# The expert layers' second matrix turned round: its rows stationary, the products moving, gathered rows summed in SBUF

## The chip, the core and the metric

The kernel runs on one core of a Trainium2 chip. It is one launch. The metric is the device time of one execution in microseconds (us), the median of several. All times of the trace are counted from the start of the profiled span, and all of them come from one profiled execution.

## The reference, cut to what matters

The model has two layers. Each has a mixer (layer 0 convolution and gating, layer 1 a short convolution) and then a PEER block, a mixer over 128 x 128 = 16384 single-neuron experts. Width is 1024, 512 positions, 8 heads with 16 experts each. The part that the change touches is the PEER block:

```
q = h @ wq; s1, i1 = top16(q1 @ keys1); s2, i2 = top16(q2 @ keys2)
best, j = top16(s1 + s2);  e = i1[..] * 128 + i2[..]
gate = softmax(best)
act  = gelu(einsum("thkd,td->thk", u_tab[e], h))
out  = einsum("thk,thkd->td", gate * act, v_tab[e])
x    = x + g2 * out
```

Everything is float32. The next step is an RMS norm of x: the mean of squares over the 1024 channels.

## The kernel before, in words

Activations lie transposed: x, h_hi and h_lo are [128 channels, 8 blocks, 512 positions]. Each float32 matmul is done as three on a faster format: a rounded high part and the rest as low part, hi x hi, hi x lo and lo x hi. The stream of 512 KB weight tiles goes through a ring of four (`w_raw`). ScalarE rounds each tile (`w_hi`, two buffers and `w_hi_first`), VectorE or GpSimd (POOL in the profile) subtracts (`w_lo`), TensorE multiplies. All engines are written by hand in order, with counting semaphores; nothing schedules them.

The PEER block treats positions in two ways. For the first 128 positions the 128 chosen experts' rows are fetched with indirect DMAs and multiplied on VectorE. For the other 384 positions both tables are streamed as a whole (128 tiles each) and the gates are zero where an expert was not chosen:

- The first table ("u", lines 1596 to 1606): rows of the table stationary, h moving, 384 columns, 24 matmuls a tile. ScalarE applies gelu and stores the activations in DRAM. Between them come the top-16 searches, one-hot gates and the dots of the first block's rows.
- The second table ("v", `accumulate`, lines 1639 to 1668): for each of 128 tiles VectorE multiplies activations by gates (`gated`, L1189), ScalarE rounds the product to h_hi (`prod_hi`, L675), VectorE makes the low part (`prod_lo`, L1197) and `w_lo` (`w_low`, L1203). TensorE accumulates over all 128 tiles into six PSUM banks, 3 position blocks x 2 halves of the 1024 channels, with a product block stationary and 512 columns of the table moving. Beside it VectorE adds one fetched row a tile for the first 128 positions (`axpy`, L1240) into `rows`, the two PSUM banks 6 and 7. `two_ahead` keeps VectorE two tiles ahead, so after the low parts of the last tile it has three row sums left.

At the end of a layer's second table the result lies position by position. ScalarE copies the six banks to SBUF (`v_out`, L769), VectorE the row sum (L1257), TensorE transposes 8 x 4 blocks (L1676), and VectorE updates x with eight operations (L1261). ScalarE squares x (L618), POOL adds four of the squares (L513), TensorE sums the rest and these over the channels with a matrix of ones (L1556, L1558), and the root and the norm follow. In layer 0 a projection comes next; ScalarE rounds its second tile ahead of the squares (`make_hi`, L602), and POOL makes its low part (`make_lo`, L467) ahead of the additions. Its first tile is rounded when the last but one tile of the second table is done.

SP issues the streamed loads in program order, and between them loads of modulation rows into a ring of four, the third of which is the last third of `oh_words`.

Of the kernel before, what the change touches and what calls it, by code (L numbers as in the profile page):

```python
# [27 lines left out]
ALU = mybir.AluOpType  # L28
# [3 lines left out]
P = 128  # L32
D = 1024
KC = D // P
# [106 lines left out]
def build(nc, stream, u_rows, mod_rows, x_in, c_in, cols_in, sk_in, ws_in, bs_in, out, act_dram, gate_dram, x_dram):  # L141
    with ExitStack() as ctx:
# [134 lines left out]
        v_out = part(12288, TB, D)  # L277

        def u_row(n):
# [13 lines left out]
                 "c_ready mod_ready hi_ready lo_ready tile_done bank_done evac hh_ready hl_ready x_ready "  # L293
# [4 lines left out]
                 "g_head tap_diag tap_mm x_st x_ld half0 half1 back sq_sum sq_pool oh_cmp c_col_ready shift_mm").split()  # L298
# [16 lines left out]
        def out_bank(m, n):  # L315

            return 2 * ((m + 1) % DB) + n

        BACK_BANK = [2, 4, 0, 6, 3, 1, 7, 2]
# [33 lines left out]
        def _(sp):  # L353
# [43 lines left out]
            for l in range(2):  # L397
# [190 lines left out]
        def _(act):  # L588
# [69 lines left out]
            def peer_act(l):  # L658
# [215 lines left out]
        def _(dve):  # L874
# [118 lines left out]
            def peer_dve(l):  # L993
# [234 lines left out]
                def axpy(n, at=0):  # L1228
# [5 lines left out]
                    else:  # L1234
                        weight = dots[:, n:n + 1]
                        if n == 0:
                            V.tensor_scalar(rows[:], v_row_ring[:, s, :], weight, None, ALU.mult).then_inc(S["axpy"], 1)
# [16 lines left out]
                dve.wait_ge(S["axpy"], (l + 1) * SLOTS)  # L1254
                for n in range(2):
                    half = slice(n * 512, (n + 1) * 512)
                    V.tensor_copy(v_out[:, 0, half], rows[:, half]).then_inc(S[f"half{n}"], 1)  # L1257
# [201 lines left out]
        def _(pe):  # L1459
# [109 lines left out]
            def peer_pe(l):  # L1569
# [69 lines left out]
                def accumulate(grp, s, start, stop):  # L1639
# [4 lines left out]
                    if stop:  # L1644
                        order = [(m, n) for n in range(2) for m in range(DB)]
# [183 lines left out]
```

## Time and profile before

| | us |
|---|---|
| median of three runs | 2869.28 (2867.5 to 2869.56) |
| the profiled execution: its time | 2869.78 |
| its span in the trace | 2867.5 |
| TensorE busy | 2821.7 |
| VectorE busy | 2306.5 |
| ScalarE busy | 1213.5 |
| GpSimd busy | 1199.4 |

The span has two long stages a layer. The first table is streamed from about 327 to 909 us in layer 0, the second from 909 to 1433, and in layer 1 they end at 2322 and 2845. Busy times are sums of the records of an engine that do not count twice what overlaps; a matmul's record includes the time in which it drains, so the step from the start of one to the start of the next is what it costs. The remaining time is the mixers, the retrieval and the norms.

### The profile page before, as it was taken

The page shows a single profiled execution, that of the slowest core. Times are in us where ns is not written, and L with a number is a line of the kernel's source. Part 1 is how long each engine was busy: PE and PEld are TensorE (multiplying, and loading weights), DVE is VectorE, ACT ScalarE, POOL GpSimd, SP SyncE. Part 2 cuts the span into 40 slices and gives each one's busy share as a digit, 9 for nine tenths or more (in the row PEclk, how much of TensorE's full clock was granted, in tenths as well). Part 3 has the DMA queues.
Part 4 walks back from the last instruction along what each step waited for, and adds up shares of the span by engine and source line. Part 5 has one row for each costly group of instructions (what it writes and reads, how often), then busy time and mean ns, then how long its engine had stood idle before and what let it go on. Part 6 is the DMA issues. An engine that isn't in the chain of part 4 may idle for free.

```text
span 2867.5 us, 46518 instructions
## 1 busy us (share of the span) xinstructions
PE 2821.7 (98%) x15014; PEld 2493.2 (87%) x15014; DVE 2306.5 (80%) x4275; ACT 1213.5 (42%) x1602; POOL 1199.4 (42%) x790
## 2 busy tenths in 40 slices
PE   7999999999999999999999999999999999999998
PEld 5767999999999888888878789999999988888886
DVE  6995799989994888888864608999899758888887
ACT  3443433346663333333332424333566533333333
POOL 2623488873235222222134345888622442222221
PEclk8999999999999999999999999999999999999999
DMA  6347588899999999999945234988999999999996
GB/s 270 140 145 257 194 282 283 294 323 359 365 375 367 355 352 354 355 355 352 350 152 171 79 104 156 315 284 294 325 376 371 363 371 351 353 354 354 350 355 215
DMA packets 362280, 847.47 MB, mean 296 GB/s; under 512 B 31136, under 2 KB 193056, under 8 KB 361504
## 3 DMA queue, kind: packets, MB, share of 16 engines
q1 hardware_dynamic: 238736, 477.96, 47.8%
q0 software_dynamic: 73728, 268.47, 25.9%
q10 hardware_dynamic: 49680, 99.27, 9.0%
q8 instruction: 80, 1.31, 0.2%
q14 instruction: 56, 0.46, 0.1%
HBM read 740.19 MB, written 105.38 MB: 295 GB/s over the span
## 4 chain that ended last, share of the span: by engine, by line
PE 90%; DVE 6%; ACT 1%; DMA 1%; issue 1%; ACTq 0%; SPq 0%; POOL 0%; DVEq 0%
PE bank L1603 12%; PE bank L1605 12%; PE bank L1604 12%; PE bank L1654 12%; PE bank L1655 12%; PE bank L1656 12%; PE bank L1476 4%; PE bank L1478 4%; PE bank L1477 4%; PE bank L1624 3%; DVE rows L1334 2%; PE bank L1581 1%; DVE shared L928 1%; DMA shared<-mod_rows 1%; PE bank L1492 0%
## 5 line engine op out<-in xcount | busy, mean ns | idle before, releaser
L602 ACT ACTIVATE w_hi<-w_raw 128x1024 fp32r<-128x1024 f32 x342 | 361.8, 1059 | 667.8 <-PE bank L1656 656.4
L1654 PE MATMUL bank<-w_hi,h_hi 128*128 128x512 f32 x1536 | 597.7, 389 | 0.7 <-DVE h_lo L1197 0.7
L1655 PE MATMUL bank<-w_hi,h_lo 128*128 128x512 f32 x1536 | 597.6, 389 | 0.0
L1656 PE MATMUL bank<-w_lo,h_hi 128*128 128x512 f32 x1536 | 597.6, 389 | 0.0
L543 POOL DMA_INDIRECT shared<-stream,v_idx x256 | 248.2, 970 | 761.5 <-DVE rows L1240 734.2
L1203 DVE TENSOR_TENSOR w_lo<-w_raw,w_hi 128x1024 fp32r<-128x1024 f32 x256 | 313.6, 1225 | 190.3 <-ACT w_hi L602 190.2
L1603 PE MATMUL bank<-h_hi,w_hi 128*128 128x384 f32 x1376 | 465.5, 338 | 0.0
L1605 PE MATMUL bank<-h_lo,w_hi 128*128 128x384 f32 x1376 | 460.1, 334 | 0.0
L1604 PE MATMUL bank<-h_hi,w_lo 128*128 128x384 f32 x1376 | 459.8, 334 | 0.0
L1654 PEld LDWEIGHTS bank<-w_hi,h_hi 128*128 128x128 f32 x1536 | 288.3, 188 | 61.3 <-issue 1.5
L1656 PEld LDWEIGHTS bank<-w_lo,h_hi 128*128 128x128 f32 x1536 | 288.3, 188 | 60.0
L1655 PEld LDWEIGHTS bank<-w_hi,h_lo 128*128 128x128 f32 x1536 | 288.3, 188 | 59.7
L467 POOL TENSOR_TENSOR w_lo<-w_raw,w_hi 128x1024 fp32r<-128x1024 f32 x82 | 196.9, 2402 | 315.7 <-ACT w_hi L602 274.3
L1240 DVE SCALAR_TENSOR_TENSOR rows<-shared,dots,rows 128x1024 f32<-128x1024 f32 x254 | 325.3, 1281 | 0.4
L563 POOL TENSOR_TENSOR w_lo<-w_raw,w_hi 128x1024 fp32r<-128x1024 f32 x112 | 276.0, 2465 | 90.1 <-ACT w_hi L688 76.9
L688 ACT ACTIVATE w_hi<-w_raw 128x1024 fp32r<-128x1024 f32 x168 | 178.3, 1061 | 315.0 <-PE bank L1605 314.7
L532 POOL DMA_INDIRECT x<-u_rows,u_idx x172 | 201.9, 1174 | 222.4 <-DVE x L998 200.5
L1604 PEld LDWEIGHTS bank<-h_hi,w_lo 128*128 128x128 f32 x1376 | 258.6, 188 | 0.0
L1603 PEld LDWEIGHTS bank<-h_hi,w_hi 128*128 128x128 f32 x1376 | 258.4, 188 | 0.0
L1605 PEld LDWEIGHTS bank<-h_lo,w_hi 128*128 128x128 f32 x1376 | 258.3, 188 | 0.0
L1476 PE MATMUL bank<-h_hi,w_hi 128*128 128x512 f32 x608 | 237.6, 391 | 0.8 <-issue 0.4
L1478 PE MATMUL bank<-h_lo,w_hi 128*128 128x512 f32 x608 | 236.5, 389 | 0.0
(231 smaller groups left out, 5090.7 us busy)
## 6 DMA issues: line engine op xcount, KB each, us to landing
w_raw<-stream SPq DMA_DIRECT2D x600, 512.0 KB, 5.5
gate_dram<-shared ACTq DMA_DIRECT2D x96, 512.0 KB, 9.4
shared<-gate_dram SPq DMA_DIRECT2D x128, 384.0 KB, 6.2
act_dram<-act_words ACTq DMA_DIRECT2D x248, 192.0 KB, 5.5
shared<-act_dram SPq DMA_DIRECT2D x248, 192.0 KB, 5.6
oh_words<-mod_rows SPq DMA_DIRECT2D x60, 512.0 KB, 4.8
oh_ic<-mod_rows SPq DMA_DIRECT2D x20, 512.0 KB, 5.6
shared<-mod_rows SPq DMA_DIRECT2D x16, 512.0 KB, 14.8
```

The costliest lines, as they stand in the source:

```text
L563: nc.gpsimd.tensor_tensor(u_lo(j), w_raw[:, j % RING, :], u_hi(j).bitcast(F32), ALU.subtract).then_inc(S["lo_ready"], 1)
L602: nc.scalar.activation(hi_of(grp, s), w_raw[:, s, :], ACT.Copy).then_inc(S["hi_ready"], 1)
L1203: V.tensor_tensor(w_lo[:, s % 2, :], w_raw[:, s, :], w_hi[:, s % 2, :].bitcast(F32), ALU.subtract).then_inc(S["lo_ready"], 1)
L1240: V.scalar_tensor_tensor(out=rows[:], in0=v_row_ring[:, s, :], scalar=weight, in1=rows[:], op0=ALU.mult, op1=ALU.add).then_inc(S["axpy"], 1)
L1476: MM(o, hi, h_hi[:, k, :], start=(k == 0), stop=False)
L1478: ins = MM(o, hi, h_lo[:, k, :], start=False, stop=(k == KC - 1))
L1603: MM(o, hi, h_hi[:, k, P:T], start=(k == 0), stop=False)
L1604: MM(o, lo, h_hi[:, k, P:T], start=False, stop=False)
L1605: ins = MM(o, hi, h_lo[:, k, P:T], start=False, stop=(k == KC - 1))
L1654: MM(o, p_hi, hi, start=start, stop=False)
L1655: MM(o, p_lo, hi, start=False, stop=False)
L1656: ins = MM(o, p_hi, lo, start=False, stop=stop)
```

## The change

The second table's use of TensorE is turned. Its rows are now stationary in blocks of 128 channels, and the product of activations and gates, 3 x 128 columns, moves: 8 channel blocks x 3 matmuls. The output comes out transposed already, in columns 128 to 511 of each of eight banks. The row sum of the first 128 positions moves from `rows` to `acc`, the last third of `oh_words` in SBUF, and TensorE transposes it block by block into columns 0 to 127 of the same banks, in the last tile, each behind its bank's last matmul. The copies to `v_out` and `v_out` itself go. In layer 1 the load of the modulation row that uses that third waits until the transposes have read `acc`.

```diff
-        v_out = part(12288, TB, D)
+        acc = oh_words[:, 2 * D:3 * D]
...
-        BACK_BANK = [2, 4, 0, 6, 3, 1, 7, 2]
+        OUT_BANK = [5, 0, 1, 2, 3, 4, 6, 7]
+        FIRST_ORDER = [0, 3, 4, 5, 1, 2, 6, 7]
...
+                    if l and g == 2:
+                        continue
                     for m in range(MOD_B + l * MOD_C + g * each, MOD_B + l * MOD_C + (g + 1) * each):
+                        if l and g == 3:
+
+                            sp.wait_ge(S["back"], KC)
+                            load_mod_b(m - 1)
                         load_mod_b(m)
...
-                for m, n in [(m, n) for n in range(2) for m in range(DB)]:
-                    if (m, n) == (DB - 1, 1):
-                        act.wait_ge(S["tile_done"], BASE[f"v{l}"] + EXPERT_TILES)
-                    else:
-                        act.wait_ge(S["bank_done"], l * (2 * DB - 1) + n * DB + m + 1)
-                    nc.scalar.copy(v_out[:, 1 + m, n * 512:(n + 1) * 512], ps[out_bank(m, n)][:]
-                                   ).then_inc(S[f"half{n}"], 1)
...
-                    V.scalar_tensor_tensor(out=rows[:], in0=v_row_ring[:, s, :], scalar=weight, in1=rows[:],
+                    V.scalar_tensor_tensor(out=acc, in0=v_row_ring[:, s, :], scalar=weight, in1=acc,
                                            op0=ALU.mult, op1=ALU.add).then_inc(S["axpy"], 1)
...
-                    for m, n in order:
-                        p_hi = product(h_hi, s)[:, m, :]
-                        p_lo = product(h_lo, s)[:, m, :]
-                        hi = w_hi[:, s % 2, n * 512:(n + 1) * 512]
-                        lo = w_lo[:, s % 2, n * 512:(n + 1) * 512]
-                        o = ps[out_bank(m, n)][:]
...
+                    p_hi, p_lo = product(h_hi, s), product(h_lo, s)
+                    for n, k in enumerate(FIRST_ORDER if start else range(KC)):
+                        bank = OUT_BANK[k]
+                        hi = w_hi[:, s % 2, k * P:(k + 1) * P]
+                        lo = w_lo[:, s % 2, k * P:(k + 1) * P]
+                        o = ps[bank][:, P:T].rearrange("p (m t) -> p m t", t=P)
...
+                        MM(o, hi, p_hi, start=start, stop=False)
+                        MM(o, lo, p_hi, start=False, stop=False)
+                        ins = MM(o, hi, p_lo, start=False, stop=stop)
+                        if n == KC - 1:
+                            ins.then_inc(S["tile_done"], 1)
+                        if stop:
+                            if k == 0:
+                                pe.wait_ge(S["axpy"], (l + 1) * SLOTS)
+                            nc.tensor.transpose(ps[bank][:, 0:P], acc[:, k * P:(k + 1) * P], ident[:]
+                                                ).then_inc(S["back"], 1)
```

The three pieces of the order that follow are from the end of the second table in layer 0. First TensorE before, from the last bank of the last tile on (`shared` is `v_out`; `half0` counts the copies):

```order
L1654 MATMUL bank5<-w_hi,h_hi 128x512
L1655 MATMUL bank5<-w_hi,h_lo 128x512
L1656 MATMUL bank5<-w_lo,h_hi 128x512
L1654 MATMUL bank1<-w_hi,h_hi 128x512
L1655 MATMUL bank1<-w_hi,h_lo 128x512
L1656 MATMUL bank1<-w_lo,h_hi 128x512
L1676 MATMUL bank2<-ident,shared 128x128 [waits half0]
L1676 MATMUL bank2<-ident,shared 128x128 x3
L1676 MATMUL bank4<-ident,shared 128x128 [waits half0]
L1676 MATMUL bank4<-ident,shared 128x128 x3
```

Now the same place after the change, where the last tile starts (`oh_words` is `acc`, `bank0` to `bank5` and `rows` are the eight banks):

```order
L1645 MATMUL bank5<-h_hi,w_hi 128x384 [waits ph_ready,pl_ready,lo_ready,hi_ready]
L1646 MATMUL bank5<-h_hi,w_lo 128x384
L1647 MATMUL bank5<-h_lo,w_hi 128x384
L1653 MATMUL bank5<-ident,oh_words 128x128 [waits axpy]
L1645 MATMUL bank0<-h_hi,w_hi 128x384
L1646 MATMUL bank0<-h_hi,w_lo 128x384
L1647 MATMUL bank0<-h_lo,w_hi 128x384
L1653 MATMUL bank0<-ident,oh_words 128x128
L1645 MATMUL bank1<-h_hi,w_hi 128x384
L1646 MATMUL bank1<-h_hi,w_lo 128x384
L1647 MATMUL bank1<-h_lo,w_hi 128x384
L1653 MATMUL bank1<-ident,oh_words 128x128
```

The transposes have moved from behind the last tile into it, four a bank have become one, and the wait for the row sum (`axpy`) stands behind the tile's third matmul; everything from the second bank on is queued behind it. The last matmul of the tile, which tells ScalarE that the tile is done, stands 20 matmuls and 7 transposes behind that wait.

ScalarE at the same place, before. `w_hi_first` is the projection's first tile, the next `w_hi` its second, L618 the squares of x:

```order
L675 ACTIVATE h_hi<-shared 128x3x128 [waits tile_done,p_ready]
L602 ACTIVATE w_hi_first<-w_raw 128x1024 [waits tile_done,ld0]
L769 COPY shared<-bank2 128x512 [waits bank_done]
L769 COPY shared<-bank4 128x512 [waits bank_done]
L769 COPY shared<-bank0 128x512 [waits bank_done]
L769 COPY shared<-bank3 128x512 [waits bank_done]
L769 COPY shared<-bank5 128x512 [waits bank_done]
L769 COPY shared<-bank1 128x512 [waits tile_done]
L602 ACTIVATE w_hi<-w_raw 128x1024 [waits tile_done,ld1]
L618 ACTIVATE shared<-x 128x512 [waits x_ready] x8
```

And after the change (L605 is what L602 was, L621 what L618 was):

```order
L678 ACTIVATE h_hi<-shared 128x3x128 [waits tile_done,p_ready]
L605 ACTIVATE w_hi_first<-w_raw 128x1024 [waits tile_done,ld0]
L605 ACTIVATE w_hi<-w_raw 128x1024 [waits tile_done,ld1]
L621 ACTIVATE shared<-x 128x512 [waits x_ready] x8
L605 ACTIVATE w_hi<-w_raw 128x1024 [waits tile_done,ld2]
```

The six copies are gone; the rounding of the projection's second tile still waits for the whole last tile and still stands ahead of the squares.

## Rows read from the trace of the kernel before

**Rows 1.** The page: granted clock in 40 slices, chain of waits by line.

```profile
PEclk8999999999999999999999999999999999999999
...
PE bank L1603 12%; PE bank L1605 12%; PE bank L1604 12%; PE bank L1654 12%; PE bank L1655 12%; PE bank L1656 12%; PE bank L1476 4%; PE bank L1478 4%; PE bank L1477 4%; PE bank L1624 3%; DVE rows L1334 2%; PE bank L1581 1%; DVE shared L928 1%; DMA shared<-mod_rows 1%; PE bank L1492 0%
```

**Rows 2.** Timeline, TensorE, second table: start us, length us, engine, line, operation.

```profile
1200.02 0.39 PE L1654 MATMUL bank<-w_hi,h_hi 128*128 128x512 f32 x1
...
1212.26 0.39 PE L1654 MATMUL bank<-w_hi,h_hi 128*128 128x512 f32 x1
```

**Rows 3.** Timeline, TensorE, first table.

```profile
449.75 0.33 PE L1603 MATMUL bank<-h_hi,w_hi_first 128*128 128x384 f32 x1
...
455.47 0.33 PE L1603 MATMUL bank<-h_hi,w_hi 128*128 128x384 f32 x1
```

**Rows 4.** Waits of TensorE, 905 to 1433 us (total, times, longest); timeline of VectorE.

```profile
PE bank L1654 <- DVE h_lo L1197: 0.7, 1, 0.7
...
923.07 0.56 DVE L1189 TENSOR_TENSOR shared<-shared 128x384 f32<-128x384 f32 x1 [2.49 <-issue]
```

**Rows 5.** Line 1603: count, length ns min/median/max, first and last start.

```profile
L1603 PEld LDWEIGHTS bank<-h_hi,w_hi x1376: 187/188/192, 326.9 to 2321.8; 128*128 128x128 f32 x197
```

**Rows 6.** Timeline, all engines, end of layer 0.

```profile
1427.39 4.07 DVE L1240 SCALAR_TENSOR_TENSOR rows<-shared,dots,rows 128x1024 f32<-128x1024 f32 x3
...
1428.50 0.39 PE L1654 MATMUL bank<-w_hi,h_hi 128*128 128x512 f32 x1
...
1428.76 1.06 ACT L602 ACTIVATE w_hi_first<-w_raw 128x1024 fp32r<-128x1024 f32 x1 [2.61 <-PE bank L1656]
...
1429.97 2.41 POOL L467 TENSOR_TENSOR w_lo_first<-w_raw,w_hi_first 128x1024 fp32r<-128x1024 f32 x1 [24.11 <-ACT w_hi_first L602]
...
1432.59 1.47 PE L1676 MATMUL bank<-ident,shared 128*128 128x128 f32 x12
1433.27 1.06 ACT L602 ACTIVATE w_hi<-w_raw 128x1024 fp32r<-128x1024 f32 x1
1433.29 2.07 DVE L1261 SCALAR_TENSOR_TENSOR x<-bank,mod,x 128x512 f32<-128x512 f32 x3 [0.52 <-PE bank L1676]
...
1434.23 5.09 ACT L618 ACTIVATE shared<-x 128x512 f32<-128x512 f32 x8
...
1436.74 4.11 POOL L513 TENSOR_TENSOR shared<-shared 128x512 f32<-128x512 f32 x3
...
1440.93 1.10 PE L1558 MATMUL bank<-shared,ones 128*128 128x512 f32 x2
```

**Rows 7.** Timeline, all engines, end of layer 1.

```profile
2839.81 4.06 DVE L1240 SCALAR_TENSOR_TENSOR rows<-shared,dots,rows 128x1024 f32<-128x1024 f32 x3
...
2845.72 2.07 DVE L1261 SCALAR_TENSOR_TENSOR x<-bank,mod,x 128x512 f32<-128x512 f32 x3 [0.52 <-PE bank L1676]
...
2849.82 0.70 PE L1556 MATMUL bank<-shared,ones 128*128 128x512 f32 x1 [1.15 <-ACT shared L618]
```

**Rows 8.** Page: costliest groups; line 998; timeline of VectorE in the layer-1 projection.

```profile
L1203 DVE TENSOR_TENSOR w_lo<-w_raw,w_hi 128x1024 fp32r<-128x1024 f32 x256 | 313.6, 1225 | 190.3 <-ACT w_hi L602 190.2
...
L1240 DVE SCALAR_TENSOR_TENSOR rows<-shared,dots,rows 128x1024 f32<-128x1024 f32 x254 | 325.3, 1281 | 0.4
...
L998 DVE SCALAR_TENSOR_TENSOR x<-x,rows x172: 1209/1215/1224, 394.5 to 2300.6; 128x1024 f32<-128x1024 f32 x172
...
1477.21 0.69 DVE L1433 TENSOR_TENSOR shared<-shared 128x512 f32<-128x512 f32 x1 [6.67 <-ACT shared L610]
1477.94 0.49 DVE L1434 TENSOR_SCALAR shared<-shared,cols 128x512 f32<-128x512 f32 x1
```

**Rows 9.** Timeline, start of the second table in layer 0; line 1189.

```profile
898.25 2.40 POOL L563 TENSOR_TENSOR w_lo<-w_raw,w_hi 128x1024 fp32r<-128x1024 f32 x1 [1.76 <-ACT w_hi L688]
...
898.58 2.48 DVE L1189 TENSOR_TENSOR shared<-act_words,shared 128x384 f32<-128x384 f32 x1 [10.85 <-ACT act_words L697]
...
L1189 DVE TENSOR_TENSOR shared<-shared x248: 545/550/559, 923.1 to 2835.7; 128x384 f32<-128x384 f32 x124
```

More of the change, by code:

```diff
@@ L297, in build @@
                  "g_ev p_ready ph_ready pl_ready z_free ident_ready ht_ready idx_ready dot dot_act weight axpy "
-                 "g_head tap_diag tap_mm x_st x_ld half0 half1 back sq_sum sq_pool oh_cmp c_col_ready shift_mm").split()
+                 "g_head tap_diag tap_mm x_st x_ld back sq_sum sq_pool oh_cmp c_col_ready shift_mm").split()
         S = {n: sem(n) for n in names}
@@ L1236, in axpy @@
                         if n == 0:
-                            V.tensor_scalar(rows[:], v_row_ring[:, s, :], weight, None, ALU.mult).then_inc(S["axpy"], 1)
+                            V.tensor_scalar(acc, v_row_ring[:, s, :], weight, None, ALU.mult).then_inc(S["axpy"], 1)
                             return
                     dve.wait_ge(S["axpy"], at + (l * SLOTS + n))
-                    V.scalar_tensor_tensor(out=rows[:], in0=v_row_ring[:, s, :], scalar=weight, in1=rows[:],
+                    V.scalar_tensor_tensor(out=acc, in0=v_row_ring[:, s, :], scalar=weight, in1=acc,
                                            op0=ALU.mult, op1=ALU.add).then_inc(S["axpy"], 1)
@@ L1253, in peer_dve @@
                         axpy(i * RING + s)
[L1254 to L1257, printed above, removed]
                 dve.wait_ge(S["x_ld"], 16 * (l + 1))
@@ L1260, in peer_dve @@
                     dve.wait_ge(S["back"], l * KC + k + 1)
-                    ins = V.scalar_tensor_tensor(out=x[:, k, :], in0=ps[BACK_BANK[k]][:], scalar=modc(l, 5, k),
+                    ins = V.scalar_tensor_tensor(out=x[:, k, :], in0=ps[OUT_BANK[k]][:], scalar=modc(l, 5, k),
                                                  in1=x[:, k, :], op0=ALU.mult, op1=ALU.add)
@@ L1642, in accumulate @@
                     pe.wait_ge(S["pl_ready"], grp * RING + (l * EXPERT_TILES + s + 1))
-                    order = [(m, n) for m in range(DB) for n in range(2)]
-                    if stop:
-                        order = [(m, n) for n in range(2) for m in range(DB)]
-                    for m, n in order:
-                        p_hi = product(h_hi, s)[:, m, :]
-                        p_lo = product(h_lo, s)[:, m, :]
-                        hi = w_hi[:, s % 2, n * 512:(n + 1) * 512]
-                        lo = w_lo[:, s % 2, n * 512:(n + 1) * 512]
-                        o = ps[out_bank(m, n)][:]
-                        if start and out_bank(m, n) < 2:
-                            pe.wait_ge(S["evac"], banked + EXPERT_TILES - 1 + out_bank(m, n))
-                        MM(o, p_hi, hi, start=start, stop=False)
-                        MM(o, p_lo, hi, start=False, stop=False)
-                        ins = MM(o, p_hi, lo, start=False, stop=stop)
-                        if stop and (m, n) != order[-1]:
-                            ins.then_inc(S["bank_done"], 1)
@@ L1659, in accumulate @@
-                    ins.then_inc(S["tile_done"], 1)
+                    p_hi, p_lo = product(h_hi, s), product(h_lo, s)
[4 more added lines that the diff above has]
+                        o = ps[bank][:, P:T].rearrange("p (m t) -> p m t", t=P)
+                        if start and bank < 2:
+                            pe.wait_ge(S["evac"], banked + EXPERT_TILES - 1 + bank)
+                        if start and bank == 6:
+                            pe.wait_ge(S["dot"], (l + 1) * SLOTS)
+                        MM(o, hi, p_hi, start=start, stop=False)
[8 more added lines that the diff above has]
+                                                ).then_inc(S["back"], 1)
@@ L1668, in peer_pe @@
                     accumulate(last, s, False, s == RING - 1)
-                for k in range(KC):
-                    pe.wait_ge(S[f"half{k // 4}"], (l + 1) * TB)
-                    if k == KC - 1:
-                        pe.wait_ge(S["x_ready"], XR[2 + 2 * l] - KC + 1)
-                    for b in range(TB):
-                        ins = nc.tensor.transpose(ps[BACK_BANK[k]][:, b * P:(b + 1) * P], v_out[:, b, k * P:(k + 1) * P],
-                                                  ident[:])
-                    ins.then_inc(S["back"], 1)
             pe.wait_ge(S["inputs"], 16 * N_INPUTS)
```

4 lines of the change are left out of this document (1 added, 3 removed).

## The prediction

> **What bounds the kernel now.** I read the busy times first, then the chain of waits, then the timeline of the two long stages of each layer, then the end of each second-matrix stage. TensorE is busy for 2821.7 of 2867.5 us, at a granted clock that the page shows as 9 tenths or more in all slices but the first, and in the chain that ended last the three lines of the second-matrix loop (L1654 to L1656) alone hold 36% [rows 1]. The reader is to see two things in the timeline. First, in the loop the matmuls follow each other without a gap: from the start at 1200.02 to the start at 1212.26 (the first and last of 55 rows) there are 54 steps, so one 512-column matmul takes 226.7 ns of TensorE's time, though its own record says 0.39 us (records overlap) [rows 2]. A tile is 18 of them: 4.08 us. Second, the stage before it, which streams the first matrix, already works the way the change wants: rows of the table stationary, 384 activation columns moving. There 33 steps lie between 449.75 and 455.47 (the first and a later one of 34 rows), so 173.3 ns each [rows 3]. In the whole of both second-matrix stages TensorE waited once (layer 0, tile 4), 0.7 us for the low part of a product [rows 4]. So whatever a matmul costs there goes straight into the time, and VectorE, ScalarE and the DMA queues have slack.
>
> **Part 1: 18 matmuls of 512 columns become 24 of 384.** The columns are the same: 18 x 512 = 24 x 384 = 9216 a tile. What changes is the count. The two pitches differ by 53.3 ns for 128 columns, which is the 2.4 GHz level, and leave 226.7 - 213.3 = 13.4 and 173.3 - 160 = 13.3 ns that every matmul costs whatever its width. Six more matmuls a tile cost 6 x 13.3 = 80 ns: a tile goes from 4.08 to 24 x 173.3 = 4.16 us. I count the 127 tiles ahead of the last one of each layer here, and the last tile with the end below: 2 x 127 x 0.080 = **+20.3 us**. None of it lies beside other work, since TensorE does not wait there.
> What the trace does not show is this exact form: the new moving operand is three pieces of 128 columns that lie 512 apart, and the output is the same 384 columns. The bounds are the nearest rows. Above: a weight load's record lasts 188 ns (187 to 192) [rows 5]; if loads could not overlap here, a matmul would take 188 ns and a tile 4.51 us, +110 us in all. Below: no fixed part, 160 ns, a tile of 3.84 us, -61 us. I take 173.3 because it is measured on the same stationary form, the same width and the same two loads of w_hi around one of w_lo.
> On the fixed part the Trainium skill (TensorE: Matmul & The Clock Gate, Back-to-back issue gap) gives N/2.4 + 2.5 ns for a single stream. By it the tile would go from 3.885 to 3.90 us and the change would cost 3.8 us instead of 20.3. The trace does not agree: it shows 13.3 ns in both stages.
>
> **Part 2: the end of a layer's stage.** Times from here are counted from the first matmul of the last tile, t = 1428.50 in layer 0 [rows 6]. Before: the tile ends at 4.09, 32 transposes follow, the first x update starts at 4.79 (1433.29), one update each 0.66 us, and in layer 1 the same distance holds (from the three row sums at 2839.81 to the update at 2845.72 it is 5.91 us, in layer 0 5.90) [rows 7]. After: the copies, the two VectorE copies and 24 of 32 transposes are gone; one transpose follows each bank, but the first of them waits until all 128 gathered rows are summed, and everything behind it on TensorE waits with it, the rest of the last tile too.
> When is the sum there? The last three row sums start at 1427.39, 2.97 us after tile 126 started; with tiles of 4.16 that is t - 1.19. Writing PSUM one sum took 1.281 us and three in a chain 4.07 (so 0.11 between them) [rows 6, 8]. With source and destination in SBUF the nearest op of that size took 1.215 us, and a dependent SBUF op starts 0.73 us after one that lasts 0.69, so 0.04 between [rows 8]. The last sum ends at -1.19 + 2 x 1.26 + 1.22 = 2.55. TensorE goes on at about 2.60: it has **stalled 2.1 us** after its first three matmuls (0.52).
> Then seven banks at 3 x 0.173 and transposes at 1.47 / 12 = 0.12 [rows 6]: the last matmul is through at 2.60 + 0.12 + 7 x 0.52 + 6 x 0.12 = 7.1. Before, the first update began 0.70 after the first of four transposes; with one it is 0.70 - 3 x 0.12 = 0.34, so at 2.94.
> Layer 1: updates start 1.85 earlier. The squares' matmuls stood at 2849.82 [rows 7], 8.90 after t (which is 2839.81 + 1.11 here); they would follow at 7.05, but TensorE has its last transpose until 7.2. So **-1.7 us**.
> Layer 0 has one instruction more behind the wait: ScalarE's rounding of the projection's second tile (w_hi) waits for the whole last tile, and it stands ahead of the eight squares of x on ScalarE. Before it started at 4.77, with the squares at 5.73, POOL's w_lo behind it, POOL's additions of squares at 8.24 and the last matmul of the sum at 12.43 [rows 6]. It starts 0.26 after a tile's end (1428.76 against 1428.50), so now at 7.35. Squares, w_lo, additions and sum all hang on it: **+2.6 us**. The x updates come earlier in this layer too, but nobody can use them.
> **Part 3: edits at nothing.** The row sums move from PSUM to SBUF inside the loop: VectorE sat idle 190.3 / 256 = 0.74 us a tile ahead of w_lo [rows 8], so 0.07 us less work a tile changes nothing, and TensorE would not see up to 0.7 more. The modulation row that used the buffer now waits on SP for the transposes, and the next weight load with it (at about t + 7 instead of issuing before); the work that covers it is the norm: the sum of squares alone ends after t + 12, and the projection that reads these tiles comes behind it. The one wait of TensorE goes back to VectorE, which had sat idle 2.49 us at 923.07 ahead of a product (no engine had released it, so I take it for the transfer of its activations) [rows 4]. That transfer doesn't hang on TensorE's pace, and four slower tiles take 4 x 0.08 of the wait: **-0.3 us**.
> **Sum:** 20.3 + 2.6 - 1.7 - 0.3 = +20.9 us. The profiled execution took 2869.78 us, so **2890.7 us**. That execution was 0.5 us above the median of the three (2869.28), which I leave in.
>
> **Rivals.**
> *The row sum loses the SBUF port in layer 0 (8%).* POOL starts a 2.41 us w_lo subtraction at t + 1.47 (1429.97) [rows 6], and the last row sum starts at -1.19 + 2 x 1.26 = 1.33, only 0.14 earlier. In this trace a VectorE op of 0.55 us that read two SBUF operands took 2.48 beside such a subtraction, starting 0.33 after it (898.58 against 898.25) and ending 0.4 after its end [rows 9]. Before, the sum had one operand in PSUM. If the gap in the chain stays 0.11, the last sum starts at 1.47, a tie; if it loses, it ends at 3.88 + 1.2 = 5.1 instead of 2.55, and layer 0 is 2.5 us later: 2893.2. The Trainium skill (SBUF — State Buffer, Who interferes with whom) says that a VectorE op with two SBUF inputs contends with a GpSimd op that reads SBUF and that the later one blocks; the trace agrees.
> *The strided moving operand or the loads cost more (3%).* Up to +110 us, 2980; from 174 ns on, each ns is 6.1 us. Against it: the same loads ran at 173.3.
> *Cost goes by columns alone (2%).* 226.7 x 384/512 = 170.0 ns, tile 4.08: no change in the loop, then +2.6 - 1.7 - 0.3: 2870.4. Against it: rows 3 themselves. The formula of the skill named above would land near here, at 2874.
> *Not slower (3%).* One mechanism: the fixed 13.3 ns is not paid by products as a moving operand. It decides at 170.0 ns a matmul: below it the tile is shorter than 4.08; at the bound of 160 the time is 2869.8 - 61 + 0.6 = 2809. For it speaks only that this form is not in the trace; against it that both stages with their different operands show the same 13.3.
>
> **How the numbers follow.** Forecast 84%, with its own range 2888.5 to 2892.5 (0.3 ns of pitch is 1.8 us, and the start of the last sum moves both ends). The range for 8 in 10 takes in the port rival and a pitch off by up to half a nanosecond: 2887.5 to 2895. A change of 0.2% (5.7 us) is what a measurement of this kernel can tell. Faster holds the last rival, 3%; within 0.2% the column rival, 2%; slower all else, 95%.
>
> **What would show it.** The new matmuls at 0.173 us from start to start, 4.16 us a tile, and no new waits of TensorE but one of about 2 us in each layer's last tile, released by the row sum. In layer 0 the squares on ScalarE start about 8.3 us after the last tile's start, behind the rounding; in layer 1 about 4 us after. Row sums of about 1.22 us. The forecast is wrong if the pitch is not 173, if a wait shows up between tiles, or if a row sum beside POOL's subtraction lasts over 2 us.

## The result and the profile after

| | before | after |
|---|---|---|
| median, us (range) | 2869.32 (2867.5 to 2869.56), four runs | 2896.43 (2895.06 to 2897.52), four runs |
| the profiled execution: its time | 2869.78 | 2897.52 |
| its span | 2867.5 | 2895.8 |

The changed kernel is slower by 27.1 us, a ratio of 1.0094 (95% interval 1.0082 to 1.0106). The forecast was 2890.7 with a range of 2887.5 to 2895. The direction is right, the size is not: the time lies 5.7 us above the forecast and 1.4 above the range.

Six stretches account for the 28.3 us between the spans. t is again the start of the first matmul of a layer's last tile. A layer's end runs from t to the first matmul of the projection in layer 0, and to the end of the span in layer 1.

| | before | after | measured | forecast |
|---|---|---|---|---|
| ahead of the stage of layer 0 | 909.34 | 910.20 | +0.86 | 0 |
| loop of layer 0, first matmul to t | 519.16 | 529.01 | +9.85 | +9.9 |
| end of layer 0 | 20.29 | 28.74 | +8.45 | +2.6 |
| projection to the stage of layer 1 | 873.68 | 872.76 | -0.92 | 0 |
| loop of layer 1 | 518.46 | 528.38 | +9.92 | +10.2 |
| end of layer 1 | 26.57 | 26.71 | +0.14 | -1.7 |

The forecast of a loop is 127 x 0.080 = 10.2, less the 0.3 at the start of layer 0. The first and the fourth row are no part of the change. Two of the experiments below (transposes last, POOL waits), which have the same instructions ahead of the stage as after, reach it at 909.21 and 910.30, so up to about a microsecond either way is what executions differ by.

The loops did what the forecast said. The timeline of TensorE after, in the window of [rows 2] (start us, length us, engine, line, operation):

```profile
1200.01 0.34 PE L1645 MATMUL bank<-h_hi,w_hi 128*128 128x384 f32 x1
...
1212.49 0.34 PE L1645 MATMUL bank<-h_hi,w_hi 128*128 128x384 f32 x1
```

Between these two starts lie 72 steps, 173.3 ns each, where [rows 2] had 226.7. It is the pitch of the first table's stage in [rows 3]. The page shows little of the rest: its granted clock, and the group of the row sums (count, busy time, mean ns):

```profile
PEclk8999999999999999999999999999999999999999
...
L1236 DVE SCALAR_TENSOR_TENSOR oh_words<-shared,dots,oh_words 128x1024 f32<-128x1024 f32 x254 | 327.1, 1288 | 0.4
```

The clock row reads as in [rows 1], since a slice is 72 us wide. The row sum, which was to become shorter in SBUF, has a mean of 1288 ns against 1281 in [rows 8]. The waits of TensorE from 1430 to 1460 us (waited for, total us, times, longest us) have two entries, and neither is as forecast:

```profile
PE bank L1653 <- DVE oh_words L1236: 4.2, 1, 4.2
PE bank L1548 <- ACT shared L621: 3.7, 1, 3.7
```

The wait for the row sum is 4.2 us long, not 2.1. The second entry is new: ahead of the sum of squares TensorE waits 3.7 us, where it waited 1.15 before [rows 7]. The timeline of the end of layer 0, all engines, answers to [rows 6]; a bracket is the engine's idle time before the row and what ended it:

```profile
1438.01 6.08 DVE L1236 SCALAR_TENSOR_TENSOR oh_words<-shared,dots,oh_words 128x1024 f32<-128x1024 f32 x3
...
1439.21 0.34 PE L1645 MATMUL bank<-h_hi,w_hi 128*128 128x384 f32 x1
...
1440.67 2.34 POOL L470 TENSOR_TENSOR w_lo_first<-w_raw,w_hi_first 128x1024 fp32r<-128x1024 f32 x1 [24.66 <-ACT w_hi_first L605]
...
1444.15 0.47 PE L1653 MATMUL bank<-ident,oh_words 128*128 128x128 f32 x1 [4.25 <-DVE oh_words L1236]
...
1445.38 0.42 PE L1653 MATMUL bank<-ident,oh_words 128*128 128x128 f32 x1
...
1446.55 0.42 PE L1653 MATMUL bank<-ident,oh_words 128*128 128x128 f32 x1
...
1451.23 1.06 ACT L605 ACTIVATE w_hi<-w_raw 128x1024 fp32r<-128x1024 f32 x1 [10.70 <-PE rows L1647]
...
1452.19 4.25 ACT L621 ACTIVATE shared<-x 128x512 f32<-128x512 f32 x8
...
1454.94 5.40 PE L1548 MATMUL bank<-shared,ones 128*128 128x512 f32 x8 [3.70 <-ACT shared L621]
```

Three things are to be seen. The three row sums take 6.08 us, not 4.07. From one transpose to the next a bank takes 1.17 us (1445.38 to 1446.55), where the forecast had 3 x 0.173 + 0.12 = 0.64. And the eight matmuls that add the squares take 5.40 us, where the same eight take 3.70 in an experiment below (transposes last, layer 1) that shows them at full clock. The windows of TensorE (stretch, its length, busy time and matmuls, granted clock, share of the DMA engines, GB/s) give the clock:

```profile
1439.50:1443.00 3.50, 0.40 (x3) 0.91 0.27 103
1443.00:1444.00 1.00, 0.00 (x0) 0.50 0.00 0
1444.00:1449.00 5.00, 4.85 (x18) 0.50 0.00 0
1449.00:1452.00 3.00, 2.24 (x14) 0.96 0.00 0
1454.00:1461.00 7.00, 6.06 (x10) 0.76 0.37 150
```

Late in the wait for the row sum the granted clock fell to 0.50, the 1.2 GHz level. It stayed there while TensorE worked from 1444 to 1449, and was back at the 2.4 GHz level soon after. It was low a second time while the squares were added. In the trace of before, the stretch from the tile's end to the last squares (1433 to 1441 us) shows 1.00. The chain of waits over this stretch (start us, us, what) shows which of the row sums was long. The second and the third of the sums, of which the first started at 1438.01:

```profile
1439.40 1.29 DVE oh_words L1236
...
1440.79 3.32 DVE oh_words L1236
```

The starts are 1.39 us apart. The third sum started at 1440.79, 0.12 us behind POOL's subtraction (1440.67), and took 3.32 us. Layer 1 has no such subtraction. There the sums take 4.06 us, the wait is 2.23, and the clock falls all the same, here only once TensorE works again, as the windows say:

```profile
2869.00:2872.00 3.00, 0.78 (x5) 1.00 0.00 0
2872.00:2876.00 4.00, 3.99 (x16) 0.57 0.00 0
```

### The profile page after: what moved, and what is told of

It is laid out like the page before. It is cut to its first block, busy times and chain, and to the rows that moved or that the text cites. A ratio compares the mean times of both kernels' runs of the same rounds, so it can differ in the third digit from the quotient of the medians.

```text
span 2895.8 us, 49477 instructions
## 1 busy us (share of the span) xinstructions
PE 2842.2 (98%) x16502; PEld 2692.5 (93%) x16502; DVE 2304.9 (80%) x4271; ACT 1206.8 (42%) x1590; POOL 1194.2 (41%) x790
## 4 chain that ended last, share of the span: by engine, by line
PE 91%; DVE 6%; DMA 1%; ACT 1%; issue 1%; SPq 0%; POOL 0%; ACTq 0%; DVEq 0%
PE bank L1595 12%; PE bank L1597 12%; PE bank L1596 12%; PE bank L1645 9%; PE bank L1647 9%; PE bank L1646 9%; PE bank L1468 4%; PE bank L1469 4%; PE bank L1470 4%; PE bank L1616 3%; PE rows L1645 3%; PE rows L1647 3%; PE rows L1646 3%; DVE rows L1326 2%; PE bank L1573 1%
## 5 line engine op out<-in xcount | busy, mean ns | idle before, releaser
L605 ACT ACTIVATE w_hi<-w_raw 128x1024 fp32r<-128x1024 f32 x342 | 361.9, 1059 | 697.7 <-PE rows L1647 686.3
L1645 PE MATMUL bank<-h_hi,w_hi 128*128 128x384 f32 x1536 | 516.6, 336 | 0.4 <-DVE h_lo L1193 0.4
L1646 PE MATMUL bank<-h_hi,w_lo 128*128 128x384 f32 x1536 | 514.9, 335 | 0.0
L1647 PE MATMUL bank<-h_lo,w_hi 128*128 128x384 f32 x1536 | 514.9, 335 | 0.0
L1595 PE MATMUL bank<-h_hi,w_hi 128*128 128x384 f32 x1376 | 466.0, 339 | 0.0
L1597 PE MATMUL bank<-h_lo,w_hi 128*128 128x384 f32 x1376 | 460.7, 335 | 0.0
L1596 PE MATMUL bank<-h_hi,w_lo 128*128 128x384 f32 x1376 | 460.4, 335 | 0.0
L1236 DVE SCALAR_TENSOR_TENSOR oh_words<-shared,dots,oh_words 128x1024 f32<-128x1024 f32 x254 | 327.1, 1288 | 0.4
L1645 PEld LDWEIGHTS bank<-h_hi,w_hi 128*128 128x128 f32 x1536 | 289.7, 189 | 1.6 <-issue 0.7
L1646 PEld LDWEIGHTS bank<-h_hi,w_lo 128*128 128x128 f32 x1536 | 289.5, 188 | 0.0
L1647 PEld LDWEIGHTS bank<-h_lo,w_hi 128*128 128x128 f32 x1536 | 289.4, 188 | 0.0
L1596 PEld LDWEIGHTS bank<-h_hi,w_lo 128*128 128x128 f32 x1376 | 258.7, 188 | 0.0
L1595 PEld LDWEIGHTS bank<-h_hi,w_hi 128*128 128x128 f32 x1376 | 258.5, 188 | 0.0
L1597 PEld LDWEIGHTS bank<-h_lo,w_hi 128*128 128x128 f32 x1376 | 258.4, 188 | 0.0
```

Source lines behind the costliest of these rows:

```text
L605: nc.scalar.activation(hi_of(grp, s), w_raw[:, s, :], ACT.Copy).then_inc(S["hi_ready"], 1)
L1236: V.scalar_tensor_tensor(out=acc, in0=v_row_ring[:, s, :], scalar=weight, in1=acc, op0=ALU.mult, op1=ALU.add).then_inc(S["axpy"], 1)
L1595: MM(o, hi, h_hi[:, k, P:T], start=(k == 0), stop=False)
L1596: MM(o, lo, h_hi[:, k, P:T], start=False, stop=False)
L1597: ins = MM(o, hi, h_lo[:, k, P:T], start=False, stop=(k == KC - 1))
L1645: MM(o, hi, p_hi, start=start, stop=False)
```

## The experiments

Each changes the kernel after, but for one that changes the kernel before. "L0 end" and "L1 end" are the stretches of the table above.

| | median, us | the kernel before, run beside it | ratio (95%) | L0 end | L1 end |
|---|---|---|---|---|---|
| before | 2869.32 | | | 20.29 | 26.57 |
| after | 2896.43 | 2869.32 | 1.0094 (1.0082 to 1.0106) | 28.74 | 26.71 |
| transposes last | 2891.8 | 2870.08 | 1.0078 (1.0064 to 1.0092) | 23.40 | 26.33 |
| POOL waits | 2893.26 | 2870.08 | 1.0081 (1.0067 to 1.0095) | 24.42 | 26.72 |
| wait filled | 2893.84 | 2870.08 | 1.0084 (1.0070 to 1.0098) | 27.40 | 25.15 |
| transposes last, POOL waits | 2893.68 | 2870.71 | 1.0077 (1.0063 to 1.0091) | 21.67 | 27.99 |
| the same, squares first | 2894.35 | 2870.71 | 1.0081 (1.0067 to 1.0094) | 23.02 | 27.99 |
| the same, TensorE kept busy | 2892.16 | 2870.71 | 1.0075 (1.0061 to 1.0088) | 22.57 | 26.30 |
| transposes last, POOL waits, kept busy | 2888.83 | 2870.17 | 1.0063 (1.0049 to 1.0077) | 19.97 | 26.33 |

The intervals of most of them overlap, so what each shows is read in its trace, not in its median.

### The transposes behind the whole last tile

```diff
-                        if stop:
-                            if k == 0:
-                                pe.wait_ge(S["axpy"], (l + 1) * SLOTS)
-                            nc.tensor.transpose(ps[bank][:, 0:P], acc[...], ident[:])
+                    if stop:
+                        pe.wait_ge(S["axpy"], (l + 1) * SLOTS)
+                        for k in range(KC):
+                            nc.tensor.transpose(ps[OUT_BANK[k]][:, 0:P], acc[...], ident[:])
```

The loop over the banks now runs through, and the eight transposes follow it.

> The kernel after, with the eight transposes of the row sum and their wait moved behind the last tile's 24 matmuls. My theory (the stall in the last tile, the late tile end behind it, and the granted clock of 0.5 that follows the stall): TensorE runs the last tile without a stop, 4.16 us; in layer 1 the row sum is there at 2.9 us after the tile's start, so no wait, the first update of x at about 4.5; in layer 0 the row sum still takes to 4.9, a wait of about 0.7. Granted clock 1.0 in both last tiles. Both ends come back to within 0.5 us of the kernel before; total 2889.3 us (2869.3 + 20 for the tiles), 7 us less than after. Rival (the turned form itself makes the end slow, by its interleaved transposes or by something outside the last tile): less than 2 us gained, 2895 or more.

Measured 2891.8 (2890.56 to 2894.32), +21.7. The last tile ran at full pace in both layers, so the waits inside it (4.2 and 2.2 us) and the slow matmuls behind them are gone; behind the tile a wait of 0.67 us for the row sum is left in layer 0, and ScalarE's rounding starts at t + 4.42 (1442.73 against 1438.31) instead of t + 12.02. The time is still 2.5 above what was expected, and the timeline says where:

```profile
1447.84 6.26 PE L1548 MATMUL bank<-shared,ones 128*128 128x512 f32 x8 [3.45 <-ACT shared L621]
```

The squares' matmuls took 6.26 us behind a wait of 3.45. In layer 1 the same eight matmuls behind a wait of the same 3.45 us took 3.70. The windows give the clock of each:

```profile
1448.00:1450.00 2.00, 2.00 (x3) 0.50 0.72 268
2871.00:2873.00 2.00, 1.89 (x5) 1.00 0.00 0
```

So there is a second place at which the clock can fall, and it has nothing to do with the row sum: since the 24 transposes are gone, TensorE has nothing to do between the end of the tile and the first squares. Behind a wait of the same length it fell in one layer and not in the other; these rows don't tell why.

### POOL's subtraction behind the row sums

```diff
+                    if name == "od_in" and s == 0:
+                        pool.wait_ge(S["axpy"], SLOTS)
                     make_lo(BASE[name] // RING, s)
```

> The kernel after, with GpSimd's w_lo of the projection's first tile in layer 0 waiting until all row sums are done. My theory (the last row sum loses the SBUF port to this subtraction): the three last row sums take 4.06 us in layer 0 as in layer 1, not 6.08; TensorE's wait falls from 4.2 to 2.2 us, and less of the last tile runs at half clock: 2 to 3 us less than after, 2893.6. Rival (the last sum is slow for another reason, as its fetched row coming late): the three still take 6.1 us and the time stays 2896.4.

Measured 2893.26 (2891.98 to 2895.19), +23.2, against 2893.6 expected. The timeline of layer 0:

```profile
1437.88 4.06 DVE L1238 SCALAR_TENSOR_TENSOR oh_words<-shared,dots,oh_words 128x1024 f32<-128x1024 f32 x3
...
1442.00 0.33 PE L1655 MATMUL bank<-ident,oh_words 128*128 128x128 f32 x1 [2.23 <-DVE oh_words L1238]
...
1442.08 2.40 POOL L470 TENSOR_TENSOR w_lo_first<-w_raw,w_hi_first 128x1024 fp32r<-128x1024 f32 x1 [26.20 <-DVE oh_words L1238]
...
1446.77 1.06 ACT L607 ACTIVATE w_hi<-w_raw 128x1024 fp32r<-128x1024 f32 x1 [6.37 <-PE rows L1649]
```

With the subtraction moved behind the third sum, the three sums take 4.06 us instead of 6.08, as in layer 1. So the subtraction beside it is what made the third sum long, and cost 2.0 us. TensorE's wait is then 2.23 us in each layer. In layer 0 the clock held through the rest of the tile (the rounding starts at t + 7.69, where the forecast had 7.35), in layer 1 it fell as it does after. The windows of TensorE behind the wait, layer 0 and layer 1:

```profile
1442.00:1446.00 4.00, 4.00 (x26) 1.00 0.00 0
2868.00:2872.00 4.00, 4.00 (x18) 0.57 0.00 0
```

The same wait, with the same work ahead, went both ways.

### TensorE busy during the wait

```diff
                             if k == 0:
+                                for _ in range((40, 20)[l]):
+                                    nc.tensor.transpose(ps[bank][:, 0:P], ident[:], ident[:])
                                 pe.wait_ge(S["axpy"], (l + 1) * SLOTS)
```

The 40 and 20 transposes of the identity write columns that the real transpose overwrites.

> The kernel after, with dummy transposes of the identity (40 in layer 0, 20 in layer 1, 0.11 us each) issued ahead of TensorE's wait for the row sum, so that it idles less than 0.5 us. My theory (the halved clock comes from TensorE's idle time in the stall): granted clock 1.0 through both last tiles, matmuls 0.173 us apart again, layer 0 shorter by 2.3 us, layer 1 by 1.5 us: 2892.6. Rival 1 (the matmuls behind the wait are slow since float32 transposes stand between the rounded matmuls): steps of 0.32 us stay, 2896.4. Rival 2 (transposes do not count as activity for the clock): clock 0.5 as after, 2896.4.

Measured 2893.84 (2892.54 to 2894.98), +23.8, 1.2 above what was expected. This kernel shortens no wait: the sums still take 6.09 us and TensorE can't go on earlier. Only what TensorE does in the meantime differs:

```profile
1436.28 6.09 DVE L1236 SCALAR_TENSOR_TENSOR oh_words<-shared,dots,oh_words 128x1024 f32<-128x1024 f32 x3
...
1438.00 4.53 PE L1653 MATMUL bank<-ident 128*128 128x128 f32 x40
...
1443.13 0.27 PE L1655 MATMUL bank<-ident,oh_words 128*128 128x128 f32 x1
...
1443.76 0.27 PE L1655 MATMUL bank<-ident,oh_words 128*128 128x128 f32 x1
...
1447.20 1.06 ACT L605 ACTIVATE w_hi<-w_raw 128x1024 fp32r<-128x1024 f32 x1 [8.40 <-PE rows L1647]
...
1450.90 6.36 PE L1548 MATMUL bank<-shared,ones 128*128 128x512 f32 x8 [3.69 <-ACT shared L621]
```

The windows, in the middle of the dummy transposes, behind them, over the squares, and in layer 1:

```profile
1438.00:1442.00 4.00, 4.00 (x38) 1.00 0.13 47
1442.00:1446.00 4.00, 4.00 (x28) 1.00 0.00 0
1453.00:1456.00 3.00, 3.00 (x4) 0.50 0.01 4
2866.00:2870.00 4.00, 3.96 (x32) 1.00 0.02 4
```

A bank takes 0.63 us now (1443.13 to 1443.76) instead of 1.17, and the clock is 1.00. ScalarE's rounding starts at t + 9.72 instead of t + 12.02: the slow clock behind the wait cost 2.3 us in layer 0, and 1.6 in layer 1 (end 25.15 against 26.71). This shows that the fall, not the wait alone, made the last tile long. Over the squares' matmuls the clock was at 0.50 for longer than after; they took 6.36 us instead of 5.40, so that a microsecond of the 2.3 was lost again.

### Both together

The two edits, transposes last and POOL's wait.

> The kernel after with the eight transposes behind the last tile and GpSimd's first subtraction of the projection behind the row sums. My theory: no wait of TensorE at the row sum in either layer (in the kernel with the transposes last alone it was 0.67 us in layer 0), the first update of x at 4.5 us after the last tile's start in both; TensorE then idles 3.4 us for the squares, and the clock may fall there, as it did in layer 0 of that kernel (granted 0.50 for 4 us, 2.7 us lost). 0.5 to 1 us less than with the transposes last alone: 2891. Rival (the port matters only where TensorE waits in the tile): no difference, 2891.8.

Measured 2893.68 (2890.82 to 2894.01), +23.0: a miss of 2.7 us. No wait for the row sum is left and the sums take their normal time. The windows over the squares' matmuls say what was not expected:

```profile
1450.00:1454.00 4.00, 4.00 (x8) 0.66 0.07 29
2872.00:2876.00 4.00, 3.44 (x4) 0.59 0.00 0
```

The clock fell in both layers, in layer 1 too, where with the transposes last alone it had not. The squares' matmuls took 5.40 us in both layers, and the end of layer 1 is 27.99 us instead of 26.33. At the end of layer 1 the two kernels have the same instructions, and these rows don't tell why the clock fell in one of them only.

### Squares ahead of the rounding

The squares of x go ahead of ScalarE's rounding of the second projection tile, and POOL's additions ahead of its low part.

```diff
-                if (last + v_first) * RING + RING + 1 < TILES:
-                    make_hi(last + v_first, RING + 1)
...
+                if n == 2:
+                    make_hi(BASE["od_in"] // RING, 1)
...
-                    if name == "od_in" and s == 2:
+                    if name == "od_in" and s == 1:
                         add_squares(2, 0)
```

> The same, and in layer 0 the eight squares of x stand ahead of the rounding of the projection's second tile on ScalarE, and GpSimd's additions of squares ahead of that tile's subtraction. My theory (squares and additions are what ends last there): squares start with x, up to 0.3 us sooner, additions no longer behind a 2.4 us subtraction; TensorE's squares' matmuls were the later of the two, so only 0.3 us: 2890.7. Rival (the moved rounding and subtraction become late for the projection): it starts later than 20.3 us after the last tile's start, 2892 or more.

Measured 2894.35 (2892.7 to 2894.81), +23.6, 3.7 above what was expected. No gain. The squares' matmuls started at the same distance from t as without it (8.65) and ran at a lower clock, 6.76 us instead of 5.40:

```profile
1446.00:1450.00 4.00, 2.62 (x3) 0.59 0.82 331
```

The end of layer 0 is 1.35 longer than without this edit, and these matmuls are 1.36 longer. With the tile no longer late, the rounding is through at about the time at which the first x is ready: the squares start at t + 5.33 instead of 5.39, so taking it out of their way gives next to nothing. The lower clock is the difference, and whether the edit has a part in it is not shown.

### TensorE kept busy ahead of the squares

The kernel has a helper that multiplies x by the ones matrix into a bank that nobody reads. Three rounds of it now stand ahead of the sum of squares, from the point at which two of the x updates are done.

```diff
             def sum_shared_squares(n, l):
+                pe.wait_ge(S["x_ready"], XR[n] - KC + 2)
+                keep_busy(3)
```

First on top of all three edits:

> The same, and three dummy matmuls of 512 columns (float32, 0.86 us each) while TensorE waits for the squares at the end of both layers. My theory (the second loss of the kernel after is a clock that falls while TensorE waits 3.7 us for the squares): granted clock 1.0 through the squares' matmuls in both layers, 3.5 us for the eight instead of 5.4 to 6.3, 1 to 3 us less than without them: 2889 = 2869.3 + 20 for the tiles. Rival (the clock falls for another reason, or the dummies delay the squares' matmuls): 2891 or more.

Measured 2892.16 (2891.54 to 2892.97), +21.5, 3.2 above what was expected. The clock held over the squares and their matmuls took 3.66 us, but the end of layer 0 is 22.57 us, 2.6 more than in the last kernel below, and 1.9 of these are one operation. A timeline row of VectorE beside one of POOL:

```profile
1447.52 3.66 PE L1552 MATMUL bank<-shared,ones 128*128 128x512 f32 x8
...
1450.42 4.66 POOL L470 TENSOR_TENSOR w_lo<-w_raw,w_hi 128x1024 fp32r<-128x1024 f32 x2 [0.79 <-ACT w_hi L607]
...
1453.04 2.07 DVE L897 TENSOR_SCALAR var_c<-var_c 128x4 f32<-128x4 f32 x1
...
1455.14 0.17 DVE L898 TENSOR_SCALAR root_c<-var_c 128x4 int32<-128x4 int32 x1
...
1457.88 1.82 PE L1528 MATMUL bank<-act_words,ones 128*128 128x512 f32 x2 [2.42 <-DVE act_words L910]
```

An operation on 4 elements a partition, on the path to the root, took 2.07 us and ended at 1455.11, 0.03 behind the end of POOL's two subtractions (1455.08). The next of its kind took 0.17. The squares ahead of the rounding had moved these subtractions beside it; in the kernel with the three edits alone the same subtractions were over before this operation started, and it took 0.17 there. Most of the remaining 0.7 us is the clock once more: TensorE waited 2.42 us for the root instead of 0.51, nothing filled that wait, and the two matmuls behind it took 1.82 us instead of 1.12. The window over their end:

```profile
1459.00:1461.00 2.00, 2.00 (x3) 0.50 0.00 0
```

So the last kernel leaves that edit out and keeps the others:

> The kernel after with the transposes behind the last tile, GpSimd's first subtraction of the projection behind the row sums, and three dummy matmuls while TensorE waits for the squares; ScalarE's and GpSimd's order at the norm as in the kernel after. My theory (three losses at the ends, the wait in the tile, the SBUF port, the clock, and nothing else; and a 2.07 us length of a tiny VectorE operation in the kernel with all three edits came from GpSimd's moved subtraction): no VectorE operation of the norm over 0.7 us, projection 20.3 us after the last tile's start as in the kernel before, layer 1's end 26.3 us behind its last tile's start (before 26.6), and what is left against the kernel before is the tiles' 20.0 us: 2890.5 at a kernel before of 2870.5. Rival (the turned form costs more at the ends than these): 2892 or more.

Measured 2888.83 (2887.15 to 2889.14), +18.7, 1.7 below what was expected. The timeline:

```profile
1445.36 2.84 PE L1533 MATMUL bank<-x,ones 128*128 128x512 f32 x6 [0.81 <-DVE x L1255]
...
1448.04 3.66 PE L1552 MATMUL bank<-shared,ones 128*128 128x512 f32 x8
...
1453.56 0.17 DVE L897 TENSOR_SCALAR var_c<-var_c 128x4 f32<-128x4 f32 x1
```

and the windows over the transposes, the squares and the end of layer 1:

```profile
1444.00:1448.00 4.00, 3.19 (x12) 1.00 0.59 215
1448.00:1452.00 4.00, 4.00 (x11) 1.00 0.52 180
2870.00:2874.00 4.00, 4.00 (x11) 1.00 0.00 0
```

The clock is 1.00 in all three. The ends are 19.97 and 26.33 us, 0.3 and 0.2 shorter than with the kernel before. What is left is the loop: 529.10 and 528.45 us to t, +9.94 and +9.99. So this kernel is 7.6 us faster than after (8.4 when each is taken against the kernel before that ran beside it), and still slower than before by the fixed part of six matmuls a tile. Nothing that was run beats the kernel before.

### The fixed part at a third width

To price what a matmul costs whatever its width, the kernel before with each 512-column matmul of the second table cut into two of 256:

```diff
-                        MM(o, p_hi, hi, start=start, stop=False)
-                        MM(o, p_lo, hi, start=False, stop=False)
-                        ins = MM(o, p_hi, lo, start=False, stop=stop)
+                        for w, (p, t) in enumerate(((p_hi, hi), (p_lo, hi), (p_hi, lo))):
+                            for half in (slice(0, 256), slice(256, 512)):
+                                ins = MM(o[:, half], p, t[:, half], ...)
```

> The kernel before, with each matmul of 512 columns in the second table made as two of 256 with the same stationary operand (36 a tile, same columns). My theory (13.3 ns for every matmul, whatever its width): 106.7 + 13.3 = 120.0 ns from start to start, 4.32 us a tile instead of 4.08, 256 x 0.24 = 61 us more: 2930.7. Rival (the cost goes by columns alone): tile 4.08, 2869.3. Rival (a weight load of 188 ns binds narrower matmuls): 188 ns each, 6.8 us a tile, about 3560.

Measured 2931.14 (2929.3 to 2931.76), +60.4, a ratio of 1.0209 (1.0193 to 1.0224), against +61.4 expected. TensorE in the window of [rows 2]:

```profile
1200.21 0.40 PE L1656 MATMUL bank<-w_hi,h_hi 128*128 128x256 f32 x2
...
1212.45 0.40 PE L1656 MATMUL bank<-w_hi,h_hi 128*128 128x256 f32 x2
```

Between the two starts lie 51 pairs, 0.24 us each, 120.0 ns a matmul. At 2.4 GHz 256 columns are 106.7 ns, which leaves 13.3. The three widths give 226.7 - 213.3, 173.3 - 160.0 and 120.0 - 106.7 ns: the same part each time. The Trainium skill (TensorE: Matmul & The Clock Gate, Back-to-back issue gap) has 2.5 ns there, for an isolated matmul and without a budget for the weight load; worked out from it, an estimate for this kernel's 18 x 256 further matmuls is 11.5 us. By 13.3 ns they cost 61.3 us, and the kernel lost 60.4. Here every matmul brings its own weight load, and the measured part is the one to count with. Which part of the 13.3 ns is the load is not shown.

## Why the prediction was right and where it failed

**Part 1, the loop: right.** It said 173.3 ns from start to start, 80 ns a tile, +20.3 us in the two loops and -0.3 at the start of the first. Measured +9.85 and +9.92 at 173.3 ns, and the one wait at the start of the stage went from 0.7 to 0.4 us. The strided moving operand costs nothing, and the rivals by columns alone and by dearer loads are out. The run with the ends repaired has +19.9 in its loops and +19.6 in its span, so the direction of the whole rests on this step alone.

**Part 2, the length of the row sum: failed, in the term that was to be 2.55.** The prediction put 1.26 us from one sum to the next (1.22 long, 0.04 between), from operations at other places of the trace. The runs have 1.28 long and 1.39 from start to start: a sum that adds into SBUF costs what it did in PSUM, where three in 4.07 us at 1.281 each are also 1.39 apart [rows 6, 8]. Besides, the row that gave 1.215 (L998) is not the form with "source and destination in SBUF": its second input is `rows`, in PSUM. In layer 1 the sum was ready 2.86 us after t instead of 2.55, which is 0.3.

In layer 0 those tenths decided who came first. The third sum started 0.12 us behind POOL's subtraction, where the prediction had it 0.14 ahead of it, and the rival that the prediction gave 8% came true. It said 2.5 us; the sum was ready at t + 4.88 instead of 2.55, 2.3 later, of which 0.3 is the length as in layer 1 and 2.0 the port. The rows in hand pointed to the rival: -1.19 + 2 x 1.39 puts the start at t + 1.59, 0.12 behind the subtraction at t + 1.47, as it then came out. The prediction's "a tie" takes the gap of 0.11 from these rows but keeps the length of 1.22. Before the change the third sum started about as far behind the subtraction (1427.39 + 2 x 1.39 = 1430.17 against 1429.97) and was not held up; one of its inputs lay in PSUM. The Trainium skill (SBUF — State Buffer, Who interferes with whom), cited there, holds that the later of the two is held up for the whole of the other's run. The runs agree to 0.2 us: the subtraction had 2.22 us to go when the sum started, and the sum took 2.0 longer than without it.

**Part 2, the price of the stall: failed, in the step "TensorE goes on at about 2.60", from which seven banks were laid at 3 x 0.173 + 0.12.** The wait was priced by its length, and the matmuls behind it at full clock. After it they ran at the 1.2 GHz level in both layers. With TensorE kept at work in the wait the same tile ends 2.3 us earlier in layer 0 and the layer's end is 1.6 shorter in layer 1, which answers to the 2.3 and 1.5 that were missing.

**Part 2, "24 of 32 transposes are gone": right, and a cost was overlooked.** Before, they filled the time between the tile and the first squares; TensorE waited 1.15 us there [rows 7]. After, it waits 3.7, and the clock can fall behind that wait too. In layer 0 the eight matmuls took 5.40 us instead of 3.70; ScalarE's squares ran faster by 0.8 than in [rows 6] (4.25 against 5.09) since nothing held them up any more, which gave some of it back. From the rounding to the projection it is 16.72 us against 15.52 before, so this place costs 1.2.

**ScalarE's rounding behind the tile: right.** In layer 0 the squares, POOL and the sum hang on it, as told. It started at t + 12.02 where the forecast had 7.35: 4.67 us, half of it the late row sum and half the clock behind it (2.3 each).

**Part 3, edits at nothing: right.** In both loops TensorE waits no more than before, and apart from the two waits shown its list of waits has no new entry, so the modulation row that is loaded late was covered.

**The sum.** Forecast +20.9, spans +28.3. The 7.4 between them are 2.3 (row sum, mostly port), 2.3 and 1.2 (clock, twice in layer 0), 0.3 and 1.5 (sum and clock in layer 1), less 0.2 in the loops. The port was in the range as a rival, the clock was in no case of it, and it carried the time over the upper end.

**What stays open.** Whether the clock falls behind a given wait is not settled. Behind 2.23 us it fell in layer 1 of two kernels and held in layer 0 of one of them; behind 3.45 us it fell in one layer of the run with the transposes last and held in the other, and fell in both layers when POOL's wait was added, which changes nothing in layer 1. What is shown is that it did not fall in any gap that was filled with matmuls (both layers' last tile in one kernel, ahead of the squares in two). In the kernel with TensorE kept busy on top of all three edits it fell behind the one long gap that nothing filled, 2.42 us. The gaps of a median to the sum of its parts, some tenths to one microsecond, were not traced further.

## What to carry to other kernels

Count matmuls, not only columns: where TensorE sets the pace, each has its fixed part (13.3 ns here, with a weight load for each), and turning a product from 512 to 384 moving columns pays it a third more often. Price a new stall of TensorE twice, once for its length and once for the work behind it at half clock, and ask the same of every place where a change takes work away from it; some throw-away matmuls in the gap were worth 1.6 to 2.3 us a gap here, where the clock would have fallen without them. Where it would have held they give nothing: the end of layer 1 is 26.33 us with them and was 26.33 us without them in the kernel with the transposes last alone. And where two engines' starts come out within 0.2 us of each other on paper, take the durations from the very chain that runs there (here 1.39 us from start to start, not 1.26), and count the loser's case as a likely one, or force the order.

## What the runs showed of the hardware that was not expected

- A VectorE operation with a single input of 4 elements a partition was held up as well: 2.07 us instead of 0.17 beside POOL's subtraction (TensorE kept busy on top of all three edits), ending 0.03 us after it, where only operations with two inputs from SBUF were thought of.
- A VectorE sum of 128 x 1024 float32 costs 1.28 us whether it adds into PSUM or into SBUF, and in a chain on one accumulator 1.39 us from start to start in the traces of both.
- The granted clock fell to 0.50 within a wait of 4.2 us of TensorE, and behind waits of 2.2 and 3.5 us in one layer and not in the other.
